# Conditioning modulation of a two-block model: weight loads by row blocks of 2048 columns instead of column chunks of 512

**Profile.** How to read it: one execution, slowest core, us unless ns; L and a number is a source line. 1 busy time by engine, 2 the same in 40 slices (tenths; PEclk the granted TensorE clock), 3 DMA queues, 4 the chain that set the end, 5 groups by cost and what they waited for, 6 DMA issues and landing times. The chain is left out here.

```text
span 3546.8 us, 31260 instructions
## 1 busy us (share of the span) xinstructions
PE 2965.9 (84%) x11470; PEld 2090.7 (59%) x11470; DVE 1868.6 (53%) x2361; ACT 1139.1 (32%) x1835; POOL 2387.2 (67%) x1132
## 2 busy tenths in 40 slices
PE   6899999999986666665556775559999999999999
PEld 2677778788863333332222222228888888888887
DVE  1676454641457787868888787761128521211121
ACT  2422244544421111111122111124445344444443
POOL 0344575668846666756677667848767688888887
PEclk7899999999998888877777887879999999999999
DMA  9899754346659999999999999976545456666554
GB/s 381 297 349 325 251 164 131 125 142 214 233 228 425 425 427 425 427 425 427 413 427 426 425 427 423 427 314 202 169 146 197 141 167 198 210 206 204 190 190 166
DMA packets 318276, 1018.99 MB, mean 287 GB/s; under 512 B 21912, under 2 KB 26612, under 8 KB 250796
## 3 DMA queue, kind: packets, MB, share of 16 engines
q1 hardware_dynamic: 241152, 475.59, 39.0%
q0 software_dynamic: 73728, 536.90, 35.9%
q10 hardware_dynamic: 3244, 4.51, 0.3%
HBM read 1012.71 MB, written 4.23 MB: 287 GB/s over the span
## 5 line engine op out<-in xcount | busy, mean ns | idle before, releaser
L654 POOL TENSOR_TENSOR block_weights_lo<-weight_ring,block_weights_hi 128x1024 fp32r<-128x1024 f32 x608 | 1482.3, 2446 | 634.3 <-ACT block_weights_hi L647 525.4
L1733 PE MATMUL banks<-up_rows,pick_diagonal 128*128 128x512 f32 x1024 | 685.1, 831 | 481.2 <-DMA up_rows<-peer_up,picked_experts 426.5
L647 ACT ACTIVATE block_weights_hi<-weight_ring 128x1024 fp32r<-128x1024 f32 x608 | 641.1, 1059 | 978.0 <-PE banks L2762 317.9
L1733 PEld LDWEIGHTS banks<-up_rows,pick_diagonal 128*128 128x128 f32 x1024 | 264.5, 271 | 870.2 <-issue 779.9
L1642 POOL DMA_INDIRECT up_rows<-peer_up,picked_experts x256 | 477.3, 1865 | 346.9 <-PE banks L1733 121.2
L2000 DVE CUSTOM_DVE_ANT_0 down_rows<-down_rows,h_tokens 128x2048 f32<-128x2048 f32 x256 | 584.5, 2291 | 218.8 <-DMA down_rows<-peer_down,picked_experts 213.6
L1634 POOL DMA_INDIRECT down_rows<-peer_down,picked_experts x256 | 420.9, 1644 | 115.3 <-issue 78.1
L1960 DVE SCALAR_TENSOR_TENSOR expert_sum<-up_rows,pick_share,expert_sum 128x2048 f32<-128x2048 f32 x125 | 293.9, 2351 | 53.0 <-ACT pick_share L1841 46.4
L1838 ACT ACTIVATE pick_gelu<-pick_dots 128x2 f32<-128x2 f32 x128 | 26.0, 203 | 882.0 <-DVE pick_dots L2000 881.8
L2205 PE MATMUL banks<-block_weights_hi,h_T_hi 128*128 128x512 f32 x704 | 282.6, 401 | 6.5 <-POOL block_weights_lo L654 6.5
L2207 PE MATMUL banks<-block_weights_hi,h_T_lo 128*128 128x512 f32 x704 | 275.4, 391 | 0.0
(11 more groups left out here) (486 smaller groups left out, 4475.3 us busy)
## 6 DMA issues: line engine op xcount, KB each, us to landing
weight_ring<-w_in SPq DMA_DIRECT2D x232, 1024.0 KB, 4.9
cond_ring<-w_ada SPq DMA_DIRECT2D x128, 512.0 KB, 6.5
weight_ring<-w_ada SPq DMA_DIRECT2D x32, 1024.0 KB, 9.0
weight_ring<-w_out SPq DMA_DIRECT2D x32, 1024.0 KB, 4.9
weight_ring<-peer_query SPq DMA_DIRECT2D x16, 1024.0 KB, 16.6
weight_ring<-w_ret_out SPq DMA_DIRECT2D x8, 1024.0 KB, 4.9
weight_ring<-w_mlstm_out SPq DMA_DIRECT2D x8, 1024.0 KB, 4.8
weight_ring<-w_mem_kv SPq DMA_DIRECT2D x8, 1024.0 KB, 16.0
```

The source lines that it names most:

```text
L647: act.activation(self.hi[:, self.place(slot, h)], ring.tile[:, slot, h * self.HALF:(h + 1) * self.HALF], ACT.Copy).then_inc(self.hi_ready, 1)
L654: pool.tensor_tensor(self.lo[:, at], ring.tile[:, slot, h * self.HALF:(h + 1) * self.HALF], self.hi[:, at], ALU.subtract).then_inc(ring.us ...
L1733: mm = pe.matmul(ps[:, 4 + b], diag[:, G % 2], up[:, p % ROWS, b * CG:(b + 1) * CG], start=(G % PER_TB == 0), stop=(G % PER_TB == PER_TB - ...
```

**Old kernel.**

| | before |
|---|---|
| time, median of 3 runs | 3547.79 us (3547.64 to 3547.8) |
| the profiled execution: time | 3548.63 us |
| the profiled execution: span | 3546.8 us |
| PE / DVE / ACT / POOL busy, share of the span | 84% / 53% / 32% / 67% |
| granted TensorE clock, mean | 0.909 of full speed |
| DMA, mean over the span | 287 GB/s |
| stretch 20 to 40 us: PE busy, clock, DMA share, GB/s | 12.55 us, 0.62, 1.04, 409 |
| stretch 60 to 80 us: the same | 15.38 us, 0.74, 1.03, 386 |
| stretch 80 to 100 us: the same | 14.85 us, 0.83, 1.05, 403 |

**Reference program.**

```python
# D_MODEL = 2048, ADA_CHUNKS = 6, 256 tokens, 256 context rows
sh1, sc1, gt1, sh2, sc2, gt2 = jnp.split((jax.nn.silu(c) @ w_ada + b_ada)[:, None, :], ADA_CHUNKS, axis=-1)
csh1, csc1, cgt1, csh2, csc2, cgt2 = jnp.split(jax.nn.silu(c_ctx) @ w_ada + b_ada, ADA_CHUNKS, axis=-1)
rq, rk, rv, ... = _split_in(_modulate(x, norm1_g, sh1, sc1) @ w_in)
crq, crk, crv, ... = _split_in(_modulate(ctx, norm1_g, csh1, csc1) @ w_in)

def _modulate(x, g, shift, scale):
    return _rmsnorm(x, g) * (1.0 + scale) + shift
```

**Modification.** A tile is now one block of 128 rows and 2048 columns, so each row of a tile is 8 KB of adjacent memory and not four pieces of 2 KB. Tiles alternate between the two halves (shift, scale) of the 4096 columns, and the sum over k runs over all 16 blocks for both halves at once, in two PSUM banks. The four column positions hold four column chunks of 512, with the same k, so there are no partial sums left to add and `part_sum` is gone. After the last tiles each half is copied once and turned by four full transposes, and the bias is added by half. The fills of `x` and `ctx` come one behind each tile from tile 10 on.

```diff
@@ -216,25 +216,24 @@
         cond_wide = sb("cond_wide", [P, KB, TILE_M])
         ss = sb("square_sums", [P, 4])
         rstd = sb("rstd", [P, 4])
-        part_sum = sb("part_sum", [P, 2])
         rows_in, x_in, ctx_in = sem("rows_in"), sem("x_in"), sem("ctx_in")
         silu_done, rows_turned, cols_ready, wide_zero = sem("silu_done"), sem("rows_turned"), sem("cols_ready"), sem("wide_zero")
         squares, var_ready, root_ready, xn_ready = sem("squares"), sem("var_ready"), sem("root_ready"), sem("xn_ready")
-        part_ready, rows_out, cond_turned = sem("part_sum_ready"), sem("cond_rows_out"), sem("cond_turned")
+        rows_out, cond_turned = sem("cond_rows_out"), sem("cond_turned")
         x_turned, x_out, ada_ready = sem("x_turned"), sem("x_turned_out"), sem("ada_ready")
-        cond_rows = e.lat[:, 0, 0:2 * D]
-        ADA1 = 2 * D // CG
-        PER = CG // P
+        HALVES, QUARTERS = 2, D // CG
+        ADA1, TILES = HALVES * KB // SLOTS, HALVES * KB
+        cond_rows = e.lat[:, 0, 0:HALVES * CG].rearrange("p (h n) -> p h n", h=HALVES)
+        assert QUARTERS == TILE_K and QUARTERS * TILE_M == P
         normed = [xn[:, 0], xn[:, 1], raw[:, 0], raw[:, 1]]
-        X_FROM = 2
-        fills_after = lambda c: range((c - X_FROM) * 3, min((c - X_FROM + 1) * 3, KB)) if c >= X_FROM else ()
+        X_FROM = 10
         block = ctx.enter_context(nc.Block())
 
         @block.sync
         def _(sp):
-            ring.load_turn(sp, turn_of(e.io["w_ada"][0], slice(0, CG)), 0)
-            for c in range(1, ADA1):
-                ring.load_turn(sp, turn_of(e.io["w_ada"][0], slice(c * CG, (c + 1) * CG)), c)
+            for i in range(TILES):
+                k, half = divmod(i, HALVES)
+                ring.load(sp, i % SLOTS, e.io["w_ada"][0][k * P:(k + 1) * P, half * D:(half + 1) * D].rearrange("p (j n) -> p j n", n=CG), i // SLOTS)
             ring.load_turn(sp, turn_of(e.io["w_in"][0], slice(RK, RK + CG)), ADA1)
 
         @block.scalar
@@ -280,24 +279,21 @@
             step(dve.tensor_copy(e.cT[:], pair))
             dve.wait_ge(rows_turned, 2)
             step(dve.tensor_copy(e.cols_a[:], ps[:, 7, 0:P]))
-            dve.tensor_reduce(part_sum[:], e.ident[:].rearrange("p (j c) -> p c j", c=TILE_M)[:, 0:2], AX, ALU.add).then_inc(part_ready, 1)
-
-            def rows_of_chunk(c):
-                dve.wait_ge(ring.used, (c + 1) * SLOTS)
-                dve.tensor_copy(cond_rows[:, c * CG:(c + 1) * CG], ps[:, c % 2]).then_inc(rows_out, 1)
-
-            for c in range(ADA1):
-                if c == X_FROM - 1:
-                    dve.wait_ge(squares, 4)
-                    dve.tensor_scalar(rstd[:], ss[:], 1.0 / D, EPS, ALU.mult, ALU.add).then_inc(var_ready, 1)
-                    dve.wait_ge(root_ready, 1)
-                    step(dve.reciprocal(rstd[:], rstd[:]))
-                    for j, t in enumerate((e.x[:, 0], e.x[:, 1], raw[:, 0], raw[:, 1])):
-                        dve.tensor_scalar(normed[j], t, rstd[:, j:j + 1], None, ALU.mult).then_inc(xn_ready, 1)
-                rows_of_chunk(c)
-            dve.wait_ge(cond_turned, ADA1)
-            step(dve.tensor_tensor(e.ada[:], ps[:, 6, 0:4 * KB].rearrange("p (n v) -> p n v", v=2),
-                                   e.cols_a[:, 0:2 * KB].unsqueeze(2).to_broadcast([P, 2 * KB, 2]), ALU.add))
+            dve.wait_ge(squares, 4)
+            dve.tensor_scalar(rstd[:], ss[:], 1.0 / D, EPS, ALU.mult, ALU.add).then_inc(var_ready, 1)
+            dve.wait_ge(root_ready, 1)
+            step(dve.reciprocal(rstd[:], rstd[:]))
+            for j, t in enumerate((e.x[:, 0], e.x[:, 1], raw[:, 0], raw[:, 1])):
+                dve.tensor_scalar(normed[j], t, rstd[:, j:j + 1], None, ALU.mult).then_inc(xn_ready, 1)
+            for half in range(HALVES):
+                dve.wait_ge(ring.used, TILES - HALVES + half + 1)
+                dve.tensor_copy(cond_rows[:, half], ps[:, half]).then_inc(rows_out, 1)
+            for half in range(HALVES):
+                n = slice(half * KB, (half + 1) * KB)
+                dve.wait_ge(cond_turned, half + 1)
+                step(dve.tensor_tensor(e.ada[:, n].rearrange("p (j i) v -> p j i v", j=QUARTERS),
+                                       ps[:, 6 + half].rearrange("p (i j m) -> p j i m", j=QUARTERS, m=TILE_M)[:, :, :, 0:2],
+                                       e.cols_a[:, n].rearrange("p (j i) -> p j i", j=QUARTERS).unsqueeze(3).to_broadcast([P, QUARTERS, CG // P, 2]), ALU.add))
             dve.scalar_tensor_tensor(e.scale1[:], e.ada[:, KB:2 * KB], 1.0,
                                      e.cols_a[:, 96:112].unsqueeze(2).to_broadcast([P, KB, 2]),
                                      ALU.add, ALU.mult).then_inc(ada_ready, 1)
@@ -312,36 +308,28 @@
             pe.transpose(ps[:, 7, 0:P], rows_a[:], e.ident[:]).then_inc(rows_turned, 1)
             pe.wait_ge(cols_ready, 1)
 
-            def turn_rows(c):
-                pe.wait_ge(rows_out, c + 1)
-                for n in range(c * PER, (c + 1) * PER):
-                    mm = pe.matmul(ps[:, 6, 2 * n:2 * n + 2], cond_rows[:, n * P:(n + 1) * P], part_sum[:], start=True, stop=True)
-                mm.then_inc(cond_turned, 1)
-
-            for c in range(ADA1):
-                if c >= 2:
-                    pe.wait_ge(rows_out, c - 1)
-                for s in range(SLOTS):
-                    ring.arrived(pe, s, c)
-                    for kk in range(TILE_K):
-                        k = s * TILE_K + kk
-                        at = slice(kk * TILE_M, (kk + 1) * TILE_M)
-                        mm = pe.matmul(ps[at, c % 2], cond_wide[:, k], ring.tile[:, s, kk], start=(s == 0), stop=(s == SLOTS - 1),
-                                       tile_position=(0, kk * TILE_M))
-                    mm.then_inc(ring.used, 1)
-                if c == 0:
-                    pe.wait_ge(part_ready, 1)
-                else:
-                    turn_rows(c - 1)
-                for k in fills_after(c):
-                    if k == 0:
+            for i in range(TILES):
+                k, half = divmod(i, HALVES)
+                ring.arrived(pe, i % SLOTS, i // SLOTS)
+                for j in range(QUARTERS):
+                    at = slice(j * TILE_M, (j + 1) * TILE_M)
+                    mm = pe.matmul(ps[at, half], cond_wide[:, k], ring.tile[:, i % SLOTS, j], start=(k == 0), stop=(k == KB - 1),
+                                   tile_position=(0, j * TILE_M))
+                mm.then_inc(ring.used, 1)
+                f = i - X_FROM
+                if 0 <= f < KB:
+                    if f == 0:
                         pe.wait_ge(xn_ready, 4)
-                    if k >= 2:
-                        pe.wait_ge(x_out, k - 1)
+                    if f >= 2:
+                        pe.wait_ge(x_out, f - 1)
                     for j in range(4):
-                        tr = pe.transpose(ps[:, 4 + k % 2, j * P:(j + 1) * P], normed[j][:, k * P:(k + 1) * P], e.ident[:])
+                        tr = pe.transpose(ps[:, 4 + f % 2, j * P:(j + 1) * P], normed[j][:, f * P:(f + 1) * P], e.ident[:])
                     tr.then_inc(x_turned, 1)
-            turn_rows(ADA1 - 1)
+            for half in range(HALVES):
+                pe.wait_ge(rows_out, half + 1)
+                for i in range(CG // P):
+                    tr = pe.transpose(ps[:, 6 + half, i * P:(i + 1) * P], cond_rows[:, half, i * P:(i + 1) * P], e.ident[:])
+                tr.then_inc(cond_turned, 1)
     ring.turn += ADA1
```

**Predicted.** The prediction took the modulation phase as bound by weight loads, its savings passing nearly one for one to the kernel. Terms of 2.2, 2.7 and 1 us, about 6 us, gave 3541.8 us, range 3538.0 to 3546.0.

**Outcome.** The edit hardly moved the run time (-0.21%).

The changed kernel took 3540.73 us (median of 19 runs, 3537.13 to 3542.88), the kernel before 3547.79 us (median of 19, 3545.0 to 3552.43). The ratio is 0.9979 with a 95% interval of 0.9973 to 0.9985: between 5.3 and 9.6 us faster. The profiled execution took 3540.66 us, its span is 3538.9 us.

A forecast was written before the change was run, and what follows sets the result against it.

The forecast's parts named there:

- The bound: Modulation phase, before the barrier: bound by its weight loads, with queues at 400 to 410 GB/s in most slices.
- Packet size: Weight loads of the modulation phase: 422 GB/s instead of 409 for some 29 MB, saving about 2.2 us.
- The stalls: Dips in the modulation phase's load rate, blamed on fills and turns: 3.5 us lost, 2.7 us should come back.
- The end: End of the modulation phase: ScalarE's high part of the first `w_in` tile waits for the tile alone, perhaps 1 us earlier.
- The way to the other side: Modulation phase at slow clock: matmuls plus fill, 2.7 us against 2.5, pace the ring; could cost 10 us; slower 0.08.
- The sum: Whole kernel: the three terms for packets, dips and the phase's end together save about 6 us, 0.17%.
- a gain within 0.2%: Whole kernel: time within 0.2% of the kernel before, chance 0.56; faster by over 0.2% had 0.36.
- the case that the larger packets ran faster than its 422 GB/s: Modulation phase loads: 8 KB packets faster than the gathers', or stalls wholly gone, would gain 8 us.

**Why the prediction was right in direction and range, and which of its terms were too small.**

**The main cause.** (A fill is the four transposes that turn 128 columns of `x` and `ctx`; a turn the small matmuls that turned a chunk's result in the kernel before; a cluster, a turn and three fills one behind the other, as the kernel before had them between chunks.) The first phase is bound by the loads of its weights, and those became faster: the last of its 32 tiles came 7.86 us earlier (93.14 us, before 101.00). With all of the change but pieces of 2 KB in the place of 8 KB it came at 97.26 us, so 4.12 us are the pieces' size. With the kernel before and only the fills spread, one behind each tile, it came at 97.72 us, so 3.28 us are the stalls that the clusters made. The 0.46 us between these two runs are left for the turns and all else, hardly more than tile times differ between runs (0.33 us between two kernels with 2 KB pieces and no stall). The change broke the clusters in two ways, and either would do: with 2 KB pieces and the fills left in threes, but the turns gone, the last tile came at 96.93 us, again without a stall. Another 1.06 us were won between the last tile and the barrier, and 1.08 us with the fills spread alone, so they come from the fills as well. Together the phase is 8.92 us shorter, and the time fell by 7.06 us in the medians (ratio 0.9979, interval 0.9973 to 0.9985, or 5.3 to 9.6 us of 3547.79).

**The bound** was named rightly: weight loads, not TensorE. The small matmuls of the turns (32, which the trace has as 64), 12.3 us of TensorE's busy time, went away, and that was worth at most 0.46 us once the fills were spread. With 2 KB pieces and the fills left in threes it was worth much more: the last tile came 4.07 us earlier without the turns than in the kernel before.

**Packet size: right mechanism, term too small.** The prediction charged 29 MB at 422 in the place of 409 GB/s, 2.2 us. Measured are 4.12 us. Both factors were low. The 422 came from the gathers' packets and their time, the 409 from the rate by slices, and these two do not compare: by slices the gather stage of the kernel before ran at 425 to 427 GB/s already, and the ring reached 426 to 429. And all 33.55 MB should have been charged: at the means of the steady slices, 427 and 408 GB/s, a tile takes 2.46 us and not 2.57 us, and from the fifth tile to the last (26.11 to 93.14 us, against 26.90 to 97.26 us with 2 KB) this gives 3.33 us; 0.79 us were already won while `x` and `ctx` were loading, which the prediction had left out. The Trainium skill, DMA: Bandwidth & Descriptors, section "Why small descriptors are slow (HBM only)", gives each packet a fixed overhead of about 3 cycles; at the 850 MHz that the page gives for the fabric this is an estimate of 3.5 ns. The traces agree in direction and roughly in size: on each of the 16 engines four pieces of 2 KB take 4 x 80.3 ns at 408 GB/s and a piece of 8 KB 307.0 ns at 427 GB/s, so each of the three packets spared is worth some 4.8 ns. The same page of the Trainium skill, section "Where 436 GB/s comes from", sets the ceiling of the ports at 435 GB/s. The loads are close to it in this trace, at 426 to 429 GB/s, so by an estimate from that ceiling still larger pieces would win 2% at most; no run tried them.

**The stalls: nearly the right size, the cause right as a pair.** The prediction blamed the clusters and expected 2.7 us of 3.5 back; 3.28 us came. The runs sharpen it: three fills in a row without the turn made no stall, neither with 8 KB nor with 2 KB pieces, and turns without three fills in a row made none. In the trace before, the dips stand behind the clusters that ran at 1.2 GHz (granted clock 0.50), 4.6 us in which no slot came free; a cluster at 2.4 GHz took 2.9 us, three fills alone took 2.0 to 2.6 us, and no dip stands behind either. That part is read from the trace alone. A run with turns and clusters at a full clock throughout was not tried.

**The end: right.** ScalarE's high part of the first `w_in` tile was to start about 1 us earlier for want of a fill before it. It started 2.58 us behind the last tile, before 3.63 us; with the fills put back in threes, and so one behind the last tile, it started 0.98 us later again. The turn of eight transposes cost nothing: the scale was ready at 96.21 us, while the high part ran to 97.72 us.

**The way to the other side did not come.** It had TensorE at 1.2 GHz, with 2.7 us for a tile and its fill, pace the ring. The price was real: the first tile with a fill ran at that clock and took 2.91 us (40.71 to 43.62), more than the 2.46 us of a tile's transfer. What did not come is the condition, as the clock rose within the next tile. In the trace of the changed kernel the granted clock is 0.90 from 40 to 60 us and 1.00 from 60 to 80 us; a tile and its fill take about 1.7 us there, and TensorE waits some 0.8 us for each next tile. The stretches show busy times, granted clock, DMA share and GB/s, the timeline first the slow tile and the one behind it, then one tile, its fill and the next tile:

```profile
40.00:60.00 20.00, 14.40 (x97) 4.75 (x94) 0.72 (x1) 4.61 (x14) 0.00 (x0) 0.90 1.01 426
60.00:80.00 20.00, 13.57 (x100) 4.86 (x99) 0.00 (x0) 5.26 (x16) 0.00 (x0) 1.00 1.01 426
```

```profile
40.71 1.93 PE L316 MATMUL banks<-weight_ring,cond_wide 128*32 128x512 f32 x8 [0.52 <-DMA weight_ring<-w_ada]
...
43.62 1.28 PE L316 MATMUL banks<-weight_ring,cond_wide 128*32 128x512 f32 x8
...
58.84 1.06 PE L316 MATMUL banks<-weight_ring,cond_wide 128*32 128x512 f32 x8 [0.79 <-DMA weight_ring<-w_ada]
59.84 0.44 PE L326 MATMUL banks<-identity,lat_cols 128*128 128x128 f32 x2
60.11 0.38 PE L326 MATMUL banks<-identity,ctx_cols 128*128 128x128 f32 x2
61.26 1.06 PE L316 MATMUL banks<-weight_ring,cond_wide 128*32 128x512 f32 x8 [0.77 <-DMA weight_ring<-w_ada]
```

**The sum.** Forecast were 6 us, 0.17%, and a gain within 0.2% was called likeliest. The phase gave 8.9 us and the kernel 7.1 us, 0.21% by the ratio (its interval reaches from 0.15 to 0.27%), so that call was missed narrowly, and the step that missed most is the term of the packet size. The prediction had named 8 us for the case that the larger packets ran faster than its 422 GB/s, or that the stalls went wholly. By slices the ring did run faster, and no dip was left. That the measured time lies so near the forecast is in part luck, since the kernel lost some of what the phase had won. Up to the end of the first block the gain held nearly one for one. The last matmul of the first block, some 880 us later, starts 8.75 us earlier (989.41 us, before 998.16). Then the profiled execution loses 1.77 us: the same 48 matmuls at the start of the expert stage take longer (before, then after):

```profile
1008.28 5.62 PE L1661 MATMUL banks<-h_T,weight_ring 128*128 128x128 f32 x48 [0.69 <-ACT h_T L1801]
```

```profile
999.53 7.39 PE L1649 MATMUL banks<-h_T,weight_ring 128*128 128x128 f32 x48 [0.69 <-ACT h_T L1789]
```

The granted clock over the 5.7 us from their start is 1.00 before and 0.68 after, though TensorE was busy for the same 2.61 us in the 3.3 us ahead of them in both:

```profile
1005.00:1008.30 3.30, 2.61 (x13) 1.78 (x11) 3.30 (x6) 2.30 (x4) 0.00 (x0) 0.59 0.00 0
1008.30:1014.00 5.70, 5.70 (x51) 5.70 (x52) 0.04 (x1) 0.28 (x1) 0.00 (x0) 1.00 0.54 187
```

```profile
996.25:999.55 3.30, 2.61 (x13) 1.78 (x11) 3.30 (x6) 2.29 (x4) 0.00 (x0) 0.50 0.00 0
999.55:1005.25 5.70, 5.70 (x35) 5.70 (x36) 0.04 (x1) 0.09 (x1) 0.00 (x0) 0.68 0.49 184
```

In the changed kernel with the fills in threes these matmuls took 7.32 us as well, and with 2 KB pieces 5.62 us. Why the clock rose later there, and whether it does in every execution, stays open; it is not work that the change added. Nor is it the whole account of the rest, for most of this loss comes back: the first matmuls of the second block start 8.1 us earlier (2387.5 us, before 2395.6), and the profiled span is 7.9 us shorter. Where the expert stage gives it back was not followed. The rows show the range of starts of these matmuls, before and then after:

```profile
L2205 PE MATMUL banks<-block_weights_hi,h_T_hi x704: 387/389/793, 2395.6 to 2958.0; 128*128 128x512 f32 x176
```

```profile
L2193 PE MATMUL banks<-block_weights_hi,h_T_hi x704: 387/389/796, 2387.5 to 2950.1; 128*128 128x512 f32 x176
```

**What to carry to other kernels.**

Where a phase is bound by weight loads, cut the tiles so that a partition's share is one long run of memory, and let the column positions of the array hold what that run contains: here tiles of the same 1 MB moved 4.7% faster with rows of 8 KB than with four pieces of 2 KB (427 against 408 GB/s). Spread other TensorE work evenly behind the tiles, or make the clusters shorter: by this trace what counts is how long no slot comes free at the slow clock, not TensorE's average load. Look at the rate by slices, not at its mean: the steady level shows the pieces, the dips show the slots.

**What the runs showed of the hardware that was not expected.**

Large pieces on one queue went together with later small loads on another. The identity matrix and the vectors, loaded from ScalarE's queue at the start, let SiLU start at 13.81 us with 8 KB pieces in the ring, and at 11.13 us before (the changed kernel's row first):

```profile
13.81 0.31 ACT L252 ACTIVATE rows_b<-rows_b 32x128 f32<-32x128 f32 x1 [5.71 <-DMA identity<-k_ident]
```

```profile
11.13 0.31 ACT L253 ACTIVATE rows_b<-rows_b 32x128 f32<-32x128 f32 x1 [2.81 <-DMA identity<-k_ident]
```

`x` and `ctx` were complete some 2.3 us later too (ScalarE's first square at 25.98 us, before 23.72). It cost nothing that shows here: the rate has no dip in these slices, and the fills begin only at 42.57 us. In a kernel that needs such small loads first it could. It is the piece size that goes with it: TensorE's first transposes, which wait for these loads, came at 14.3 and 14.9 us in the two kernels with 8 KB pieces and at 11.6 to 12.3 us in those with 2 KB.
